# Gate matmuls ahead of the y matmuls in the branch products that run beside attention

**Profile.** One profiled execution on the slowest core, in us unless ns is written; L12 is line 12 of the kernel. 1 busy time (PEld: TensorE's weight loads), 2 busy tenths in 40 slices (PEclk: granted clock), 3 DMA queues, 4 the chain that ended last, 5 costly groups with the idle time before them and its releaser, 6 DMA issues.

```text
span 2012.0 us, 34435 instructions; the slowest of 8 cores (2004.9 to 2012.0 us)
## 1 busy us (share of the span) xinstructions
PE 1862.4 (93%) x11239; PEld 948.9 (47%) x11239; DVE 921.5 (46%) x1523; ACT 1339.6 (67%) x1569; POOL 464.9 (23%) x735
## 2 busy tenths in 40 slices
PE   3666999999999999999999999999999999899998
PEld 2443544454445444544554454445444544444443
DVE  5566435543643364446444633564355433222127
ACT  3784677777777777778777877777778776511123
POOL 4674112111211121111111111221121112112432
PEclk9897999999999999999999999999999999999999
DMA  5642001000110010000001000100010013065318
GB/s 157 166 113 38 25 4 30 17 7 6 27 18 6 6 27 18 6 14 19 17 9 25 9 15 9 25 14 12 6 29 9 7 44 83 3 139 104 54 23 292
DMA packets 47085, 82.07 MB, mean 41 GB/s; under 512 B 10816, under 2 KB 24640, under 8 KB 46720
## 3 DMA queue, kind: packets, MB, share of 16 engines
q1 hardware_dynamic: 32016, 56.43, 9.2%
q0 software_dynamic: 14896, 23.43, 7.8%
HBM read 85.17 MB, written 18.11 MB: 51 GB/s over the span
## 4 chain that ended last, share of the span: by engine, by line
PE 78%; DVE 9%; issue 5%; ACT 4%; POOL 2%; DMA 2%; SPq 0%; DVEq 0%; ACTq 0%; POOLq 0%
PE ST L628 20%; PE OP L645 20%; PE PJ L582 6%; PE PJ L577 5%; PE PJ L557 5%; DVE REGM L836 3%; PE PJ L586 3%; PE ST L692 2%; PE OP L690 2%; PE PJ L692 2%; PE ST L690 2%; ACT PTR L803 2%; PE PJ L498 1%; PE ST L707 1%; DVE SM L973 1%
## 5 line engine op out<-in xcount | busy, mean ns | idle before, releaser
L803 ACT ACTIVATE PTR<-ST 128x1024 bf16<-128x1024 f32 x1152 | 1150.4, 1024 | 391.2 <-PE ST L628 372.8
L836 DVE CAST REGF<-PJ 64x512 bf16<-64x512 f32 (+2 forms) x280 | 183.2, 654 | 454.3 <-PE PJ L582 183.8
L645 PE MATMUL OP<-PTR,REGF 128*128 128x512 bf16 (+3 forms) x1344 | 343.7, 348 | 11.4 <-POOL PTR L1216 8.9
L628 PE MATMUL ST<-REGM 128*128 128x512 bf16 (+3 forms) x1344 | 346.0, 351 | 8.5 <-ACT PTR L803 7.6
L628 PE MATMUL ST<-REGF 68*128 68x512 bf16 (+3 forms) x1344 | 344.2, 348 | 3.7 <-ACT PTR L803 0.7
L645 PE MATMUL OP<-PTR,REGM 128*128 128x512 bf16 (+3 forms) x1344 | 344.9, 350 | 2.3 <-DVE SM L981 2.3
L1216 POOL TENSOR_SCALAR_AFFINE_SELECT PTR<-PTR 128x128 bf16<-128x128 bf16 (+1 forms) x256 | 104.1, 407 | 739.8 <-ACT PTR L803 734.7
L645 PEld LDWEIGHTS OP<-PTR,REGF 128*128 128x128 bf16 x1344 | 124.1, 97 | 140.1 <-issue 18.9
L645 PEld LDWEIGHTS OP<-PTR,REGM 128*128 128x128 bf16 x1344 | 125.2, 98 | 130.3 <-issue 11.6
L628 PEld LDWEIGHTS ST<-REGF 68*128 68x128 bf16 x1344 | 118.2, 97 | 129.2 <-issue 35.9
L628 PEld LDWEIGHTS ST<-REGM 128*128 128x128 bf16 x1344 | 115.3, 98 | 126.7 <-issue 48.2
(11 more groups left out here) (168 smaller groups left out, 1628.9 us busy)
## 6 DMA issues: line engine op xcount, KB each, us to landing
REGF<-xl SPq DMA_DIRECT2D x33, 512.0 KB, 3.9
WT<-w_grp POOLq DMA_DIRECT2D x56, 256.0 KB, 6.5
og_rows<-SM SPq DMA_DIRECT2D x64, 128.0 KB, 1.7
REGM<-xl SPq DMA_DIRECT2D x16, 512.0 KB, 5.7
out<-REGF SPq DMA_DIRECT2D x22, 256.0 KB, 3.7
REGM<-og_rows SPq DMA_DIRECT2D x8, 512.0 KB, 9.3
REGF<-og_rows SPq DMA_DIRECT2D x8, 512.0 KB, 16.0
out<-SM SPq DMA_DIRECT2D x10, 256.0 KB, 3.1
```

The source lines that it names most:

```text
L628: t = te.matmul(ST[s][:, bank, at:at + n], lhsT=key_block(G, blk)[0:rows, :], rhs=query_tile(G)[0:rows, G.M * 512 + off:(G.M + 1) * 512], ...
L645: t = te.matmul(OP[G.slot_o][:, off:512], lhsT=value_block(G, blk), rhs=PT[G.n % 4][:, c0:c0 + n], start=(G.first and j == 0), stop=(G.las ...
L803: ae.activation(out=PT[it.n % 4], in_=ST[it.n % 2][:, :, :].rearrange("p a b -> p (a b)"), func=AF.Exp, scale=float(MLA_SCALE if it.mla el ...
L836: ve.tensor_copy(out=out, in_=in_).then_inc(*dve_done.up(*event))
```

**Old kernel.**

| | us |
|---|---|
| median of 3 runs | 2016.32 |
| the three runs | 2013.99, 2016.32, 2127.2 |
| the profiled execution | 2013.08 |
| its span on the slowest core (core 3) | 2012.0 |
| the spans of all cores | 2004.9 to 2012.0 |
| TensorE matmul busy | 1862.4 (93% of the span) |
| ScalarE busy | 1339.6 (67%) |
| VectorE busy | 921.5 (46%) |
| GpSimd busy | 464.9 (23%) |

**Computes.**

```
proj = u @ w_in        # latents, z_mla, fq, fk, fv, f_logit, z_fox, gate_a, gate_b
y_mla = (o_mla * silu(z_mla)) @ w_br_mla
y_fox = (o_fox * silu(z_fox)) @ w_br_fox
mixed = (sigmoid(gate_a) * y_mla + sigmoid(gate_b) * y_fox) @ w_out
h = h + rmsnorm(mixed, post_norm_g)
```

**Modification.** In an early branch product the eight gate matmuls now come first (e = 0 to 7) and the eight y matmuls second. The gate half has a signal of its own, ("branch gate", k), at e = 7; e = 15 signals ("branch", k) as before. At e = 0 TensorE asks only for PJX[1], which is free once ScalarE's tanh of product k - 1 is done; at e = 8 it asks only for PJX[0], which is free once VectorE's product k - 1 is done. The wait for the attention outputs (oga_in[0]) moves from e = 0 to e = 8. The plan ends a part at e = 8, goes on with the next part out of the same budget, and puts a step ("gate", p) between the two; ScalarE's tanh moves there from ("proj", p) and waits for ("branch gate", k). VectorE's product waits for ("gate", k) and for ("branch", k).

```diff
-            k = min(end, first + -(-budget // cols), first - first % each + each)
+            half = 8 if p.kind == "branch" else each
+            k = min(end, first + -(-budget // cols), first - first % half + half)
             plan.append(("part", Part(p, first, k)))
+            if p.kind == "branch" and k == half:
+                plan.append(("gate", p))
...
         for e in range(part.first, part.end):
+            c = e % 8
             if e == 0:
+                qt.wait_ge(*freed[1])
+                qt.wait_ge(chw_in[k // 4 % 3], k // 4)
+                freed[1] = (act_done, ("gate", k))
+            if e == 8:
                 qt.wait_ge(*freed[0])
                 qt.wait_ge(oga_in[0], 7)
-                qt.wait_ge(chw_in[k // 4 % 3], k // 4)
-            if e == 8:
-                qt.wait_ge(*freed[1])
-            c = e % 8
+                freed[0] = (dve_done, ("branch", k))
             if e < 8:
+                t = te.matmul(PJX[1], lhsT=CHW[k // 4 % 3][1][:, c, :], rhs=urhs(c, k % 4), start=(c == 0), stop=(c == 7))
+            else:
                 t = te.matmul(PJX[0], lhsT=CHW[k // 4 % 3][0][:, c, :], rhs=OGA[:, c, (k % 4) * 512:(k % 4 + 1) * 512], start=(c == 0), stop=(c == 7))
-            else:
-                t = te.matmul(PJX[1], lhsT=CHW[k // 4 % 3][1][:, c, :], rhs=urhs(c, k % 4), start=(c == 0), stop=(c == 7))
-            if e == 15:
-                t.then_inc(*pe_done.up(("branch", k)))
-                freed[0] = freed[1] = (dve_done, ("branch", k))
+            if c == 7:
+                t.then_inc(*pe_done.up(("branch gate", k) if e < 8 else ("branch", k)))
...
-            elif what == "proj" and it.kind == "branch":
-                qa.wait_ge(pe_done, ("branch", it.i))
+            elif what == "gate":
+                qa.wait_ge(pe_done, ("branch gate", it.i))
...
                 qv.wait_ge(act_done, ("gate", k))
+                qv.wait_ge(pe_done, ("branch", k))
```

**Forecast.** TensorE, 78% of the chain, was taken as the bound. Core 3: 2012.0 - 8.5 - 1.7 + 0.1 - 0.06 = 2001.8; slowest about 2002.0, execution 2003.1, median 2005, range 2001 to 2011.

**After the run.** Run time stayed within half a per cent, down by 0.41%.

| | before | after |
|---|---|---|
| median of 6 runs | 2016.82 us | 2007.85 us |
| the profiled execution | 2013.08 | 2006.95 |
| its span on the slowest core | 2012.0 | 2005.9 (core 3) |
| the middle of the eight cores' spans | 2010.3 | 2000.0 |
| TensorE matmul busy | 1862.4 | 1862.7 |

The ratio of the times is 0.9959 with a 95% interval of 0.9946 to 0.9971, about 8 us less (6 to 11). A few runs in which one die had a lower clock throughout are left out of all ratios here; the medians hold them.

What follows compares the result with a forecast made beforehand.

Steps and rivals of the forecast that it cites:

- The gaps: Between early branch products, TensorE no longer waits for VectorE's product before: six gaps, 7.51 + 6 x 0.16 = 8.5 us saved.
- the seventh boundary: Between products 4 and 5, where no idle time showed on TensorE: gain left at nothing.
- The clock: After the 2.48 us gap before product 6, the granted clock of 0.58 returns to the upper level: 1.7 us on core 3.
- The new waits: TensorE's waits at e = 0 for the tanh and e = 8 for VectorE's product stay hidden: no cost.
- The first product: Product 0's e = 0 now waits for the z copy, last reader of PJX[1]: a loss of 0.1 us.
- ScalarE and the end: Earlier tanh costs ScalarE's exponentials nothing (other end 3.8 us); after product 7 the exponential comes 0.06 us sooner.
- The signals: Eight more TensorE increments and VectorE waits: taken as nothing, 0.2 us by the skill's rule.
- The point: Whole kernel: slowest core about 2002.0 us, execution 2003.1, median of runs 2005.
- ScalarE in part: The early tanh blocks exponentials in ScalarE's queue: 3.8 us given back, so 2009; chance 0.11.
- slower: The tanh's wait for TH runs into VectorE's normalisation and delays exponentials and scores: up to 2030; chance 0.03.
- the clock that does not come back: The dip after product 6's gap has another, lasting cause: only 8.5 us gained, median 2006.5; chance 0.09.
- no gain: Attention's end waits for a load anchored in time, or the product is late anyway: 2013 to 2016; chance 0.07.

Runs made afterwards that it cites:

- The second comparison: The changed kernel run again, unedited, beside its variants and against the kernel before: ratio 0.9942 (0.9929 to 0.9956).

**Why the prediction was right, and where it was off.**

The predicted 10 us, 2005 in a range of 2001 to 2011, met 2007.85, 8 us less by the ratio; the mechanism was the one forecast. By its own steps:

**The gaps.** Forecast 8.5 us on every core. On the cores without a dip the stretch lost 8.6 or 8.7 (321.0 and 321.1 to 312.3 and 312.4). The tenth more is the seventh boundary, which I had put at nothing. Core 3 before, then after:

```profile
1720.40 0.60 PE L645 MATMUL OP<-PTR,REGF 128*128 128x512 bf16 x2
...
1720.95 0.81 PE L601 MATMUL PJ<-REGM,WT 128*128 128x512 bf16 x3
...
1719.24 0.60 PE L649 MATMUL OP<-PTR,REGF 128*128 128x512 bf16 x2
...
1719.68 0.81 PE L606 MATMUL PJ<-uT,WT 128*128 128x512 bf16 x3
```

Before, product 5 came 0.55 us after the start of the two value matmuls, 0.12 more than two pitches; after, it comes 0.44 behind them, at the pitch.

**The clock.** Forecast 1.7 us on core 3, measured 322.7 - 321.0 = 1.7. That the gap was its cause was an inference from one place; the two kernels with the longest gap alone and with all but it show it. What I did not see is how much the dip varies: I had one of 1.7, the runs show 0, 1.7 and 3.0 to 3.2 us behind the same gap, so the longest gap cost a core up to 5.7 us. That the 1.7 entered the time in full is partly luck: the slowest core of an execution can also be one without a dip.

**The new waits.** That at e = 0 and that at e = 8 left no row. The tight point, TH at product 6, had 1.0 us to spare in the forecast: VectorE ends at 1729.30 + 0.69 = 1729.99, the signal takes it to 1730.13, and the last gate matmul ends at about 1730.31 + 0.81 = 1731.12. Measured 1.0.

**The first product.** This step was mis-sized: 0.1 us forecast, 0.2 measured. Core 3 after:

```profile
1677.15 0.69 DVE L931 SCALAR_TENSOR_TENSOR REGF<-SM,PJ 128x512 bf16<-128x512 f32 x1 [1.39 <-ACT SM L749]
...
1677.43 0.59 PE L649 MATMUL OP<-PTR,REGF 128*128 128x512 bf16 x2
...
1678.09 1.02 PE L606 MATMUL PJ<-uT,WT 128*128 128x512 bf16 x4
```

The z copy ends at 1677.15 + 0.69 = 1677.84, and the first matmul starts 0.25 later and not 0.14; with the value matmuls from 1677.43 on it was due at 1677.86. Why it takes 0.25 was not tried and stays open. This loss lies ahead of the stretch as I measure it, so the gain of the whole change is 0.2 us smaller than that of the stretch. From the start of the z copy on, core 3 took 1997.4 - 1673.9 = 323.5 us and takes 1990.5 - 1677.15 = 313.35: 10.1 less, with a forecast of 10.2.

**ScalarE and the end.** Nothing lost on ScalarE, as forecast, also with the tanh doubled. Behind product 7 the exponential comes 0.75 us after its scores (1743.07 and 1743.82), 0.06 sooner than before.

**The signals.** No cost of the eight added increments shows: with the seventh boundary the gaps come to 8.5 + 0.12 = 8.6 us, and the stretch lost 8.6 or 8.7. The Trainium skill, TensorE: Matmul & The Clock Gate, "The cost: per-tile semaphore tail", has about 26 ns for each increment, which would be 0.2 us for eight by my estimate; the stretch, the same within 0.1 us on all cores, does not show it.

**The point.** The profiled execution took 2006.95 where the sum gave 2003.1. The changed stage is not what was off. Core 3 reached product 0 3.4 us later than before and took 0.8 us more behind the stretch, and its first full set of late matmuls stood at 1749.12, not at the 1746 that I had named. I had taken the slowest core's start from one execution. The second comparison, at 2005.25, shows how far this moves: the gain was 8.3 and 11.7 us for the same program. For a stage that is worth 10 us of 2000, the time of the slowest of eight cores can't tell 8 from 12.

The rivals: ScalarE in part and slower fell with the doubled tanh; the clock that does not come back fell with the granted clock of 1.00 in the early products on all eight cores; no gain fell with both comparisons.

**What to carry to other kernels.**

Where two accumulations meet in one operation, run first the one with the longer road behind it (here through ScalarE), and let the first matmul into a bank wait only for the last reader of that bank: of the 8.6 us the order with own banks brought 6.5 without the early signal, while the early signal with the old wait brought 4.0. Look for the gap that another engine's long job makes longest: it was a third of the idle time, and together with the clock it cost the cores 2.65 to 5.7 us, and the time 5.6 of the 11.7 us of that comparison. Measure such a change on its stage, core by core, between two matmuls, before judging it by the slowest core's time.

**What the runs showed of the hardware that was not expected.**

The same 2.5 us without matmuls, at the same place of the same program, was followed by nothing on three cores, by 1.7 us lost at the lower clock on four and by 3.0 on one; three cores of the kernel that asks for both banks lost 3.0 to 3.2. What differs is how long the lower level lasts and not the gap: on core 0 with the longest gap alone it reached from the first matmul behind the gap at 1731.06 to 1737.60, on core 3 before only from about 1732.5 to 1736.55. The other gaps brought no dip on any core, neither those of the kernel with all but the longest (at most 0.75 us idle) nor those of the kernel before, the longest of which was this one on core 3, with its two matmuls at the upper level:

```profile
1712.18 0.59 PE L601 MATMUL PJ<-REGM,WT 128*128 128x512 bf16 x2 [1.19 <-DVE REGM L996]
```

Which cores are hit changes between kernels, each seen in one execution (0, 4 and 7 were spared before, 3, 4 and 7 with the longest gap alone, 1, 3, 4 and 7 with both banks asked for). What decides this between cores was not tried and stays open.
